# Five more own places, two buffers for the last chunks, and a first block by token tiles, in a three-block kernel on eight cores

## The chip, the cores and the metric

The program runs on all 8 cores of one Trainium2 chip. Each core has a copy of every input; no core sends anything to another. The metric is device microseconds of the slowest core, from the median of several executions. One execution was profiled; its traces are per core, and core 2 is its slowest. An engine is called here as the profile calls it: PE is TensorE, DVE is VectorE, ACT is ScalarE, POOL is GpSimd, SP is SyncE.

## The reference

256 tokens of width 1024 pass through three blocks. Cut to what is computed:

```python
def first_block(x, ...):                       # two layers, DEPTH = 2
    h = x
    for i in range(DEPTH):
        m = diff_attention(h, ...) if i == 0 else short_gated_conv(h, ...)
        h = layer_norm(ALPHA * h + m, ln1_g[i], ln1_b[i])
        h = layer_norm(ALPHA * h + swiglu(h, gate[i], up[i], down[i]), ln2_g[i], ln2_b[i])
    return h

def second_block(x, mem, ...):
    x = x + parallel_mixer(rms_norm_2(x), w_in, ...)         # mLSTM heads beside stick-breaking heads
    x = x + memory_cross_attention(rms_norm_2(x), rms_norm_2(mem), wq, wkv, wo)
    x = x + peer_ffn(rms_norm_2(x), peer_wq, subkeys, u, v)
    return rms_norm_2(x, final_norm_g)

def peer_ffn(h, wq, subkeys, u, v):
    q = (h @ wq).reshape(T, 8, 2, 128)
    s = einsum('thpc,hpnc->thpn', q, subkeys)                # 8 heads, two halves, 128 keys each
    s_top, i_top = top_k(s, 16)                              # per half
    cand = s_top[:, :, 0, :, None] + s_top[:, :, 1, None, :] # 256 candidates
    best, pos = top_k(cand, 16)                              # 16 experts of 16384
    gates = softmax(best)
    return einsum('ce,ced->cd', gelu(einsum('cd,ced->ce', x, u[experts])) * gates, v[experts])
```

Weights are float32: qkv is 1024 x 3072, the gated units 1024 x 2816 (gate, up) and 2816 x 1024 (down), the conv's two projections 1024 x 3072 and 1024 x 1024, `w_in` 1024 x 3592, the memory's key and value weights 1024 x 2048.

## The kernel before, in words

**Split products.** TensorE multiplies in a rounded format, so each float32 operand is taken as a high part and a low part, and each product is three matmuls: high by high, low by high, high by low (in the code `wH`, `wL` for weights, `xH`, `xL` for tokens).

**The stream.** All weights that every core needs for all 256 tokens come as 114 chunks of 1 MB (`STREAM`, line 59; NCH = 114), each 128 x 2048. In order: 12 of qkv with memory chunks among them, 4 of wo, 22 of gate/up and 11 of down for layer 0, 12 and 4 of the conv, 22 and 11 of layer 1's unit (93 to 103), two memory chunks (104, 105), and 8 of `w_in`, called win (106 to 113). For a chunk SyncE issues the load into `raw[n % 3]` (`fetch`, line 2218), ScalarE copies it to `wH[n % 3]` (line 1092), VectorE (line 1509) or GpSimd (line 2158, in 8 pieces of 256 columns) subtracts to get `wL[n % 3]`, and TensorE uses both. A chunk is split as one part, or as two of 1024 columns (`parts_of`). SyncE fetches into a raw buffer once both splits of the chunk three before are done; ScalarE overwrites a wH once TensorE is through with the chunk three before. Which chunks GpSimd takes `on_pool` (line 100) says: of win 109, 111 and 113; VectorE takes the other five.

**Own weights.** The third block is done by each core for its own 32 tokens, laid out in quads: 4 groups of 32 rows by 256 columns. Its weights are 27 chunks of 1 MB without a split (`OWN`: own 4, ownq 2, wout 4, xq 4, xo 4, pq0 4, pq1 4, sk 1). They go into places that other tensors have left: `PLACE` (line 76) gives each chunk its slot. Slots 0 to 3 lie where old token tensors were; slots from `BESIDE` = 4 on are the three raw buffers and the halves of the wH and wL buffers, free when the last chunk in them has been split (raw) or used (wH, wL). `fetch_own` (line 2228) waits for that. sk holds the subkeys, pq0 and pq1 the query weights of the first and second half of the PEER heads.

**Turning tokens.** Before a stage the natural layout (tokens on partitions) is turned by TensorE in four groups of four 128 x 128 transposes (`turn`). `quarters(use)` gives their order: token tile by token tile, or, for a `use` in `K_FIRST`, by halves of the contraction: both tiles of the first 512 columns, then both of the rest. `turned_half` gives the count that a matmul waits for. `T_GU0`, the first gate/up stage, isn't in `K_FIRST`.

**The start.** TensorE runs 10 idle matmuls on `junk`, turns tile 0 (two groups of 4, each with a semaphore), 3 idle matmuls, turns tile 1, 3 more, and then `first_block` (line 617), the 24 matmuls of the first chunk: for each half of the chunk both token tiles.

**The attention stage.** TensorE has a main line and a filler, `att_fill`, that the table FEED feeds in between. The filler holds `qk_turn` (turned queries and keys), `mem_turn` (the turned memory, `mH` and `mL`), the V blocks, and the memory matmuls `memory(i, bank)`: `mem_turn(0)` is the first half of the memory's turn. Memory matmuls take the banks 2 and 3 in turn, which V leaves (`V <- banks`, ScalarE's line 1182).

**The mixer stage and the tail.** While the win chunks are multiplied, the mLSTM and stick-breaking work of the own tokens is threaded between, by semaphores with named counts (`MIX_P`, `MIX_V`, `MIX_A`). Of the engines' queues the calls of `split(win + i + NS)` on ScalarE and VectorE set which chunks are split where. On VectorE the tap products of the own queries are L1901, the six `km` operations L1836. Then come cross attention, `linear` (line 863) over pq0, and the key scores of the PEER heads (line 1050). `route_first` (line 2025) finds the first 8 expert numbers of the first head half (`row`, L2023) from `sc`, ScalarE's copy of bank 6. GpSimd gathers 64 times 128 rows of 4 KB (L2209): 32 of u, 32 of v, in the order u0 .. u5, v0, u6, v1 and so on; `AHEAD` = 5 and `FLIGHT` = 6 order them, NB = 9 buffers each for u and v. Before the first it waits for the scores of both head halves:

```python
        e.wait_ge(s_mixp, MIX_P["f scores 1"])
        order = [g for c in range(CHOICES + AHEAD) for g in ((s_u, c), (s_v, c - AHEAD)) if 0 <= g[1] < CHOICES]
```

## Time and profile before

| what | value |
|---|---|
| runs | 863.19, 931.96, 863.73 us, median 863.73 |
| profiled execution, its own time | 862.76 us |
| span of its slowest core (2) | 861.5 us |
| spans of cores 0 to 7 | 858.4, 859.8, 861.5, 855.3, 858.2, 860.2, 851.8, 857.8 us |
| mean granted clock of cores 0 to 7 | 0.923, 0.927, 0.929, 0.929, 0.925, 0.927, 0.932, 0.933 |
| PE, PEld | 766.3 us (89%), 658.6 us (76%) |
| DVE, ACT, POOL | 465.8 us (54%), 374.7 us (43%), 212.5 us (25%) |
| read from HBM | 191.30 MB |
| chain that ended last, by engine | PE 71%, DMA 12%, DVE 8%, ACT 6% |
| DMA rate in the last six of 40 slices | 314, 322, 336, 313 and 229 GB/s behind one of 221 |

The own time (862.76) is 1.3 us longer than the span and 1.0 us shorter than the median of the runs. Busy shares are means over stages: in the slices of the page PE is at nine tenths from the second slice to the thirty-third, and at one to five in the last seven. A time with a line number, such as L502, is that of the instructions issued at this line.

### The profile page before, as it was taken

Reading aid. Unit: us, or ns where it says so; the run is one execution under the profiler, and the core shown is the slowest. Engines: PE = TensorE matmul, PEld = TensorE weight load, DVE = VectorE, ACT = ScalarE, POOL = GpSimd, SP = SyncE. Lnnn points to the kernel's source line nnn. Section 1 sums busy time; section 2 is a strip of 40 time slices with the busy share of each in tenths; the row PEclk is TensorE's granted clock in tenths of the full one; section 3 lists DMA queues with packets and bytes.
Section 4 is the critical chain, followed back from the end, with each engine's and each line's share of the span. In section 5 each row is a group of like instructions: output and inputs, shape, how many; then the busy total and the mean of one; then the engine's idle time right before and its main releaser. Section 6 shows DMA issues by size and latency. Waiting matters only on the chain.

```text
span 861.5 us, 13759 instructions; the slowest of 8 cores (851.8 to 861.5 us)
## 1 busy us (share of the span) xinstructions
PE 766.3 (89%) x5694; PEld 658.6 (76%) x5694; DVE 465.8 (54%) x716; ACT 374.7 (43%) x567; POOL 212.5 (25%) x268
## 2 busy tenths in 40 slices
PE   7999999999999999999999999999999999513334
PEld 4877787999999888999899999988898876200001
DVE  4546553855555545687575555554485812574332
ACT  4466878644444434534464444443373721000001
POOL 0098758400000004200140000000202420255552
PEclk8999999999999999999999999999999999855555
DMA  7957424775555554565557555568557989699996
GB/s 237 302 159 195 142 99 147 224 267 189 195 192 190 209 199 151 197 245 196 193 154 245 191 196 194 172 232 289 191 198 233 339 293 340 221 314 322 336 313 229
DMA packets 33055, 192.33 MB, mean 223 GB/s; under 512 B 3884, under 2 KB 4432, under 8 KB 14944
## 3 DMA queue, kind: packets, MB, share of 16 engines
q1 hardware_dynamic: 22032, 152.51, 52.0%
q0 software_dynamic: 10816, 38.87, 14.1%
q8 instruction: 45, 0.74, 0.4%
q14 instruction: 18, 0.15, 0.1%
q10 hardware_dynamic: 144, 0.07, 0.0%
HBM read 191.30 MB, written 0.13 MB: 222 GB/s over the span
## 4 chain that ended last, share of the span: by engine, by line
PE 71%; DMA 12%; DVE 8%; ACT 6%; issue 3%; POOL 1%; SPq 0%; DVEq 0%; POOLq 0%; ACTq 0%
PE banks L552 15%; PE banks L475 13%; PE banks L474 13%; PE banks L476 13%; PE banks L502 7%; DMA rows<-in_eu,row 5%; DMA rows<-in_ev,row 3%; DMA slot<-in_pq 2%; PE banks L533 2%; ACT wH L1092 2%; PE banks L863 1%; DMA h<-in_x 1%; PE banks L464 1%; ACT Sm L1214 1%; PE banks L455 1%
## 5 line engine op out<-in xcount | busy, mean ns | idle before, releaser
L2158 POOL TENSOR_TENSOR wL<-raw,wH 128x256 fp32r<-128x256 f32 x184 | 143.9, 820 | 536.2 <-ACT wH L1092 536.2
L1509 DVE TENSOR_TENSOR wL<-raw,wH 128x2048 fp32r<-128x2048 f32 (+1 forms) x92 | 205.9, 2244 | 128.5 <-ACT wH L1092 128.5
L1092 ACT ACTIVATE wH<-raw 128x2048 fp32r<-128x2048 f32 (+1 forms) x125 | 216.8, 1745 | 77.6 <-PE banks L552 62.8
L474 PE MATMUL banks<-xH,wH 128*128 128x256 f32 x872 | 242.4, 278 | 0.0
L475 PE MATMUL banks<-xL,wH 128*128 128x256 f32 x872 | 242.4, 278 | 0.0
L476 PE MATMUL banks<-xH,wL 128*128 128x256 f32 x872 | 242.4, 278 | 0.0
L474 PEld LDWEIGHTS banks<-xH,wH 128*128 128x128 f32 x872 | 165.2, 189 | 0.0
L475 PEld LDWEIGHTS banks<-xL,wH 128*128 128x128 f32 x872 | 163.7, 188 | 0.0
L476 PEld LDWEIGHTS banks<-xH,wL 128*128 128x128 f32 x872 | 163.7, 188 | 0.0
L1073 PE MATMUL banks<-rows,actm 128*32 128x256 f32 x256 | 34.6, 630 | 75.0 <-DMA rows<-in_ev,row 52.1
L1073 PEld LDWEIGHTS banks<-rows,actm 128*32 128x32 f32 x256 | 7.3, 140 | 101.8 <-issue 72.1
L2124 DVE SCALAR_TENSOR_TENSOR prod<-rows,banks 128x1024 f32<-128x1024 f32 x32 | 38.7, 1220 | 47.9 <-DMA rows<-in_eu,row 47.9
L1324 ACT ACTIVATE sg<-banks 128x256 f32<-128x256 f32 x44 | 17.0, 385 | 103.6 <-PE banks L476 103.6
L552 PE MATMUL banks<-wL,fH 128*128 128x512 f32 x184 | 56.7, 389 | 0.0
L552 PE MATMUL banks<-wH,fH 128*128 128x512 f32 x184 | 56.7, 389 | 0.0
L552 PE MATMUL banks<-wH,fL 128*128 128x512 f32 x184 | 56.6, 389 | 0.0
L552 PEld LDWEIGHTS banks<-wL,fH 128*128 128x128 f32 x184 | 34.5, 188 | 7.2
L552 PEld LDWEIGHTS banks<-wH,fL 128*128 128x128 f32 x184 | 34.5, 188 | 7.2
L1489 ACT ACTIVATE gel<-act 128x4 f32<-128x4 f32 x8 | 1.6, 205 | 87.5 <-DVE prod L2124 87.5
L2209 POOL DMA_INDIRECT rows<-in_eu,row x32 | 30.2, 944 | 38.4 <-PE banks L1050 16.7
L552 PEld LDWEIGHTS banks<-wH,fH 128*128 128x128 f32 x184 | 34.3, 188 | 6.9
L502 PE MATMUL banks<-wH,xH 128*128 128x512 f32 x88 | 35.3, 402 | 0.0
(423 smaller groups left out, 1189.5 us busy)
## 6 DMA issues: line engine op xcount, KB each, us to landing
raw<-in_gu SPq DMA_DIRECT2D x44, 1024.0 KB, 5.6
raw<-in_dn SPq DMA_DIRECT2D x22, 1024.0 KB, 5.7
raw<-in_cin SPq DMA_DIRECT2D x12, 1024.0 KB, 5.5
raw<-in_qkv SPq DMA_DIRECT2D x11, 1024.0 KB, 8.8
raw<-in_win SPq DMA_DIRECT2D x8, 1024.0 KB, 5.6
slot<-in_pq SPq DMA_DIRECT2D x8, 1024.0 KB, 16.6
gn<-in_gains POOLq DMA_DIRECT2D x10, 512.0 KB, 10.9
raw<-in_xk SPq DMA_DIRECT2D x4, 1024.0 KB, 6.2
```

Source lines behind the costliest of these rows:

```text
L474: e.matmul(o, wh[:, w0:w0 + P], H[:, k, :], start=k == 0, stop=False)
L475: e.matmul(o, wh[:, w0:w0 + P], L[:, k, :], start=False, stop=False)
L476: t = e.matmul(o, wl[:, w0:w0 + P], H[:, k, :], start=False, stop=k == KT - 1)
L502: r = e.matmul(ps[bank + t][:, :], l[:, k, ts], w[:, kk * 512:kk * 512 + 512], start=k == 0 and m == 0, stop=k == KT - 1 and m == 2)
L533: r = e.matmul(ps[b][:, :], l[:, 2 * c + kk, ts], w[:, w0:w0 + 512], start=False, stop=kk == 1 and m == 2)
L552: r = e.matmul(ps[b][:, :], l[:, 2 * c + kk, ts], w[:, w0:w0 + 512], start=begin and m == 0, stop=False)
L1073: r = e.matmul(ps[6][quarter(g), 0:QW], actm[:, c, :], vb[c % NB][:, QW * g:QW * g + QW], start=False, stop=c == CHOICES - 1)
L1092: e.activation(wH[n % NS][:, c], raw[n % NR][:, c], ACT.Copy).then_inc(s_hi, 1)
L1509: e.tensor_tensor(wL[n % NS][:, c], raw[n % NR][:, c], wH[n % NS][:, c].bitcast(F32), ALU.subtract).then_inc(s_lov, 1)
L2124: e.scalar_tensor_tensor(prod[c % 2][:, :].rearrange("p (g x) -> p g x", g=NQ), ub[c % NB][:, :].rearrange("p (g x) -> p g x", g=NQ), 1.0, ...
L2158: r = e.tensor_tensor(wL[n % NS][:, d], raw[n % NR][:, d], wH[n % NS][:, d].bitcast(F32), ALU.subtract)
L2209: e.indirect_dma_start(ub[c % NB][:, :], None, a["eu"], bass.IndirectOffsetOnAxis(ap=row[:, c:c + 1], axis=0)).then_inc(s_u[c % NB], 16)
```

## The change

What it does, in eight parts:

1. *Start.* `first_block` becomes `first_piece(kq, t)`: tile 0's first half runs ahead of the transposes of tile 1, and the three products come in the order high by high, low tokens by high, high by low weights.
2. *First gate/up stage.* `T_GU0` joins `K_FIRST`.
3. *Attention.* Memory matmuls take banks 0 and 1, with waits for the turned memory's low part there, not for V's copy; wo waits for banks in another order. `mem_turn(0)` stands behind a `yield`, not ahead of it.
4. *Two buffers for the last six chunks.* `raw_of(n)` gives raw, wH and wL of win chunks from the third on by `w % 2`, `raw_lap` the chunk before in the same. The last two chunks are split in two parts.
5. *Own places.* Three more: `LATE_V` and `LATE_K` (where the unit's hidden values were) and `MIXED`; the temporaries of the mixer are laid out anew. PLACE is written out. Of SyncE's order five own chunks go out in the down stage, two before the mixer's rows, three behind them.
6. *First route.* It reads bank 6 directly; ScalarE's copy to `sc` comes later, behind `s_found`.
7. *Gathers.* The wait for the second scores stands ahead of the second v gather, the ninth in the order.
8. *Buffers.* The gathers' `ub` and `vb` are dealt out anew, `qw` becomes `cq` in place, and PE waits for the first row numbers ahead of the residual of the PEER stage.

```diff
-LAST = [n % NR for n in range(NCH - NR, NCH)]
-SPLIT_PLACES = [BESIDE + i for i in LAST] + [BESIDE + NR + NS * m + i for i in LAST for m in range(2)]
-PLACE = [0, 1, 2, 3, 0, 1, 2, 3, 0, 1] + SPLIT_PLACES + [2, 3, 0, 1] + SPLIT_PLACES[:4]
-SLOTS = BESIDE + NR + 2 * NS
+LATE_K, LATE_V, MIXED = range(BESIDE + NR + 2 * NS, BESIDE + NR + 2 * NS + 3)
+PLACE = [LATE_V, LATE_K, 0, 1] + [2, 3] + [6, MIXED, 9, 12] + [0, 1, 2, 3] + [4, 5, 7, 10] + [8, 11, 9, 12] + [6, 0, 2, 3] + [1]
+SLOTS = MIXED + 1
...
-    return 2 if n < 2 or name in HALVES or (name in STEADY and i < 1) else 1
+    return 2 if n < 2 or n >= NCH - 2 or name in HALVES or (name in STEADY and i < 1) else 1
...
-K_FIRST = (T_CIN, T_GU1, T_WIN)
+K_FIRST = (T_GU0, T_CIN, T_GU1, T_WIN)
...
+def raw_of(n):
+    w = n - mixer(WIN[0])
+    return n % NR if w < 2 else w % 2
+
+def raw_lap(n):
+    before = [m for m in range(n) if raw_of(m) == raw_of(n)]
+    return len(before) + 1, before[-1] if before else None
...
-    ub, vb = rows_[:NB], rows_[NB:]
+    ub, vb = rows_[NB - 1:-1], rows_[-1:] + rows_[:NB - 1]
...
+        def first_piece(kq, t):
+            wh, wl = wH[0], wL[0]
+            ts = slice(t * P, t * P + P)
+            e.wait_ge(s_hi, HI[0] + kq + 1)
+            e.wait_ge(s_th, 4 * T_X + 2 * t + 1)
+            for m, (l, w) in enumerate(((xH, wh), (xL, wh), (xH, wl))):
+                if m == 1:
+                    e.wait_ge(s_tl, 4 * T_X + 2 * t + 1)
+                if m == 2:
+                    weights(0, kq)
+                for k in (2 * kq, 2 * kq + 1):
+                    r = e.matmul(ps[t][:, :], l[:, k, ts], w[:, k * 512:k * 512 + 512], start=m == 0 and k == 0, stop=False)
+            return r
...
+            if j == 0:
+                idle(3)
+            first_piece(0, j)
+        first_piece(1, 0)
+        first_piece(1, 1).then_inc(s_used, 1)
...
                 if i < 2:
-                    e.wait_ge(s_keep, 11 + i)
+                    e.wait_ge(s_tl, 4 * T_MEM + 3 + i)
                 else:
                     e.wait_ge(s_mem, i - 1)
-                yield from memory(i, 2 + i % 2, T_MEM if i == 0 else None)
+                yield from memory(i, i % 2, T_MEM if i == 0 else None)
...
+        e.wait_ge(s_idx, 1)
         for g in range(NQ):
             e.matmul(ps[6][quarter(g), 0:QW], ident[:, quarter(g)], hQ[:, :], start=True, stop=False)
...
             e.wait_ge(s_mixp, MIX_P[f"f scores {hd}"])
+            if hd == 0:
+                e.wait_ge(s_found, 1)
             e.activation(flat2(sc[:, 2 * hd:2 * hd + 2, :]), ps[(6, 5)[hd]][:, 0:QW], ACT.Copy).then_inc(s_sc, 1)
...
-            e.wait_ge(s_sc, 1)
-            t = [step(e.max(tv[:, i, 0:8], sc[:, i, :])) for i in range(2)]
+            e.wait_ge(s_mixp, MIX_P["f scores 0"])
+            found = [ps[6][:, i * P:i * P + P] for i in range(2)]
+            t = [step(e.max(tv[:, i, 0:8], found[i])) for i in range(2)]
...
-        e.wait_ge(s_mixp, MIX_P["f scores 1"])
...
+                if i == 1:
+                    e.wait_ge(s_mixp, MIX_P["f scores 1"])
                 few_in_flight(order.index((s_v, i)))
...
+            if early in (0, 2, 4, 6, 8):
+                fetch_own((2, 3, 4, 0, 1)[early // 2])
             fetch(n)
...
+        fetch_own(5)
+        fetch(first("win") + NR)
+        fetch_own(6)
+        fetch(first("win") + NR + 1)
...
-        for n in range(BESIDE, BESIDE + 2):
+        for n in range(7, 10):
             fetch_own(n)
-        for n in range(first("win") + NR + 3, NCH):
-            fetch(n)
+        fetch(NCH - 2)
+        for n in range(10, 12):
+            fetch_own(n)
+        fetch(NCH - 1)
```

SyncE's queue behind the small loads of gains, taps and bias. First before: `in_win` at L2224 are the three last chunks of the stream, the rest own chunks (raw0 to raw2 are the raw buffers, and slot4 to slot6 are these same buffers as places; slot15 below is MIXED).

```order
L2224 DMA raw0_51<-in_win 128x2048
L2240 DMA slot0_201<-in_ownq 128x2048
L2240 DMA slot1_202<-in_ownq 128x2048
L2224 DMA raw1_52<-in_win 128x2048
L2224 DMA raw2_58<-in_win 128x2048
L2240 DMA slot2_203<-in_wout 128x2048
L2240 DMA slot3_204<-in_wout 128x2048
L2240 DMA slot0_201<-in_wout 128x2048
L2240 DMA slot1_202<-in_wout 128x2048
L2240 DMA slot4_205<-in_xq 128x2048
```

And now:

```order
L2234 DMA raw1_52<-in_win 128x2048
L2257 DMA slot15_215<-in_wout 128x2048
L2257 DMA slot9_209<-in_wout 128x2048
L2257 DMA slot12_212<-in_wout 128x2048
L2234 DMA raw0_51<-in_win 128x2048
L2257 DMA slot0_200<-in_xq 128x2048
L2257 DMA slot1_201<-in_xq 128x2048
L2234 DMA raw1_52<-in_win 128x2048
L2257 DMA slot2_202<-in_xq 128x2048
L2257 DMA slot3_203<-in_xq 128x2048
L2257 DMA slot4_204<-in_xo 128x2048
L2257 DMA slot5_205<-in_xo 128x2048
```

Both own chunks of the queries' weights and one of wout are gone from this stretch, since they are issued ahead of it, and the last two chunks of the stream stand behind three and five own chunks, not behind two. From the second xo chunk on twelve loads stand behind the last chunk of the stream.

VectorE in the mixer stage, around the own queries' tap products. Before (wL2 is the low part of chunk 110, wL1 that of 112):

```order
L1873 COPY mOT_137<-banks 128x512
L1509 TENSOR_TENSOR wL2_64<-raw2_58,wH2_61 128x2048
L1877 COPY qsT_140<-banks 128x128
L1836 SCALAR_TENSOR_TENSOR km_121<-qp0_119,ct_114,km_121 128x256 x6
...
L1888 TENSOR_TENSOR gA_145<-selt_117,gO_118 4x128
L1836 SCALAR_TENSOR_TENSOR km_121<-qp1_120,ct_114,km_121 128x256 x6
L1896 SCALAR_TENSOR_TENSOR ze_147<-zs_146 128x512
L1901 TENSOR_TENSOR qw_157<-banks,cq_135 128x4x128 x2
L1904 SCALAR_TENSOR_TENSOR ze_147<-zs_146,ze_147 128x512
L1907 TENSOR_TENSOR ze_147<-ze_147,cst_70 128x256 x2
L1509 TENSOR_TENSOR wL1_63<-raw1_52,wH1_60 128x2048
```

And now (wL0 is first the low part of chunk 110, then that of 112 in two parts):

```order
L1882 COPY mOT_141<-banks 128x512
L1885 COPY qsT_144<-banks 128x128
L1845 SCALAR_TENSOR_TENSOR km_124<-qp0_120,ct_116,km_124 128x256 x6
...
L1896 TENSOR_TENSOR gA_149<-selt_119,gO_163 4x128
L1518 TENSOR_TENSOR wL0_62<-raw0_51,wH0_59 128x2048
L1845 SCALAR_TENSOR_TENSOR km_124<-qp1_121,ct_116,km_124 128x256 x6
L1904 SCALAR_TENSOR_TENSOR ze_151<-zs_150 128x512
L1909 TENSOR_TENSOR cq_139<-banks,cq_139 128x4x128 x2
L1912 SCALAR_TENSOR_TENSOR ze_151<-zs_150,ze_151 128x512
```

The low part of chunk 110 moved from ahead of the queries' copy to between `gA` and the second group of six `km` operations; that of chunk 112 moved behind `qmO` and `zs`.

TensorE at the start of the program (ident is the unit matrix of a transpose, h the tokens, wH_59 and wL_62 the first chunk's parts). Before:

```order
L614 MATMUL banks<-junk 128x512 x10
L464 MATMUL banks<-ident,h 128x128 x8
L614 MATMUL banks<-junk 128x512 x3
L464 MATMUL banks<-ident,h 128x128 x8
L614 MATMUL banks<-junk 128x512 x3
L629 MATMUL banks<-wH_59,xH 128x512 x2
L633 MATMUL banks<-wL_62,xH 128x512 x2
L637 MATMUL banks<-wH_59,xL 128x512 x2
```

And now:

```order
L626 MATMUL banks<-junk 128x512 x10
L476 MATMUL banks<-ident,h 128x128 x8
L626 MATMUL banks<-junk 128x512 x3
L640 MATMUL banks<-wH_59,xH 128x512 x2
L640 MATMUL banks<-wH_59,xL 128x512 x2
L640 MATMUL banks<-wL_62,xH 128x512 x2
L476 MATMUL banks<-ident,h 128x128 x8
L640 MATMUL banks<-wH_59,xH 128x512 x2
```

Six matmuls of the first chunk moved ahead of the second tile's transposes, and three idle matmuls are gone.

## Rows read from the trace of the kernel before

**Rows 1.** Windows of core 2: stretch, us, busy us of PE, PEld, DVE, ACT, POOL; clock, DMA, GB/s.

```profile
130.00:140.00 10.00, 9.28 (x50) 7.76 (x50) 4.15 (x10) 9.02 (x26) 8.54 (x12) 1.00 0.29 103
...
700.00:710.00 10.00, 9.33 (x115) 6.73 (x107) 2.58 (x11) 3.57 (x11) 0.00 (x0) 1.00 0.99 326
...
730.00:740.00 10.00, 7.31 (x104) 4.00 (x106) 1.57 (x5) 1.45 (x5) 0.14 (x1) 0.93 0.98 380
```

**Rows 2.** Timeline of core 2, tail: start, us, engine, line, operation [idle before <- releaser].

```profile
731.50 4.87 PE L863 MATMUL banks<-slot,xT 128*32 128x256 f32 x80 [0.40 <-DVE xT L1962]
...
740.99 1.08 PE L1050 MATMUL banks<-slot,qsubT 128*32 128x128 f32 x16
...
742.14 0.38 ACT L1484 ACTIVATE sc<-banks 128x256 f32<-128x256 f32 x1 [6.38 <-PE banks L1050]
...
745.60 0.17 DVE L2023 SCALAR_TENSOR_TENSOR row<-ei 128x8 uint32<-128x8 f32 x1
745.98 0.64 PE L1050 MATMUL banks<-slot,qsubT 128*32 128x128 f32 x16 [0.47 <-ACT qsubT L1482]
746.94 1.09 POOL L2209 DMA_INDIRECT rows<-in_eu,row  x1 [16.69 <-PE banks L1050]
```

**Rows 3.** Waits of core 2 from 43 to 166 us: waiter, releaser: us, times, longest.

```profile
PE banks L455 <- ACT V L1182: 1.8, 1, 1.8
```

**Rows 4.** Timeline of core 2, start.

```profile
10.43 1.23 DVE L1584 TENSOR_TENSOR wL<-raw,wH 128x1024 fp32r<-128x1024 f32 x1 [0.25 <-ACT wH L1165]
11.50 1.97 PE L464 MATMUL banks<-ident,h 128*128 128x128 f32 x8 [1.40 <-DMA h<-in_x]
14.19 1.22 PE L629 MATMUL banks<-wH,xH 128*128 128x512 f32 x2
...
20.30 0.39 PE L502 MATMUL banks<-wH,xH 128*128 128x512 f32 x1
```

**Rows 5.** Timeline of core 2: memory's low part, first xk matmul, first gate/up matmul.

```profile
93.66 1.29 DVE L1648 TENSOR_TENSOR mL<-banks,mH 128x512 fp32r<-128x512 f32 x2 [1.63 <-ACT mH L1207]
...
99.67 0.39 PE L455 MATMUL banks<-mH,wH 128*128 128x256 f32 x1 [1.78 <-ACT V L1182]
...
161.52 0.36 PE L455 MATMUL banks<-xH,wH 128*128 128x256 f32 x1
```

**Rows 6.** Windows from 100 to 110 us, core 2 first, then core 0.

```profile
100.00:110.00 10.00, 10.00 (x71) 9.25 (x70) 3.56 (x9) 6.80 (x22) 6.02 (x8) 0.83 0.43 118
...
100.00:110.00 10.00, 9.61 (x78) 8.80 (x79) 4.96 (x13) 8.06 (x27) 6.48 (x9) 1.00 0.31 108
```

**Rows 7.** Timeline of core 0: the same two matmuls, first row numbers, first gather.

```profile
100.39 0.38 PE L455 MATMUL banks<-mH,wH 128*128 128x256 f32 x1 [1.76 <-ACT V L1182]
...
160.85 0.36 PE L455 MATMUL banks<-xH,wH 128*128 128x256 f32 x1
...
739.23 0.17 DVE L2023 SCALAR_TENSOR_TENSOR row<-ei 128x8 uint32<-128x8 f32 x1
...
742.27 1.02 POOL L2209 DMA_INDIRECT rows<-in_eu,row  x1 [17.76 <-PE banks L1050]
```

**Rows 8.** Timeline of core 2, mixer stage.

```profile
671.78 8.56 POOL L2158 TENSOR_TENSOR wL<-raw,wH 128x256 fp32r<-128x256 f32 x8 [15.67 <-ACT wH L1092]
...
676.60 2.44 DVE L1836 SCALAR_TENSOR_TENSOR km<-qp,ct,km 128x256 f32<-128x256 f32 x6
...
682.14 1.08 PE L926 MATMUL banks<-qw,cst 64*32 64x128 f32 x32 [0.43 <-DVE qw L1901]
...
688.36 5.62 POOL L2158 TENSOR_TENSOR wL<-raw,wH 128x256 fp32r<-128x256 f32 x8 [8.02 <-ACT wH L1092]
```

**Rows 9.** Chain of waits of core 2 from 690 to 703: start, us, what.

```profile
694.37 5.51 PE banks L502 x24
699.88 0.58 PE banks L956 x32
```

**Rows 10.** The page's DMA issues: us from issue to landing.

```profile
raw<-in_win SPq DMA_DIRECT2D x8, 1024.0 KB, 5.6
```

More of the change, by code:

```diff
@@ L345, in build @@
     prod = [sb(f"prod{i}", [P, D], off=o) for i in range(2)]
-    wk = [sb(f"wk{i}", [P, TOPK * TOPK], off=o) for i in range(4)]
     o = [OS]
@@ L426, in build @@
     s_log, s_iob = (sem(n) for n in ("s_log", "s_iob"))
+    s_found = sem("s_found")
     def low(n):
@@ L1401, in scalar @@
         st_keys(1, 5)
-        split(win + 2 + NS)
         e.wait_ge(s_wused, own_first("own") + 4)
@@ L1406, in scalar @@
         ml_conv(0, 6)
-        split(win + 3 + NS)
+        split(win + 3 + 2)
         e.wait_ge(s_gv, GV_SUM)
@@ L1414, in scalar @@
         e.activation(zq[:, :, :], banks[:, 0:2, 0:S], ACT.Copy).then_inc(s_mixa, 1)
-        split(win + 4 + NS)
+        split(win + 4 + 2)
         e.wait_ge(s_mixp, MIX_P["logits"])
@@ L1428, in scalar @@
         e.activation(qmO[:, :], qmO[:, :], ACT.Silu).then_inc(s_qm, 1)
-        split(win + 5 + NS)
+        split(win + 5 + 2)
         exp_ln()
@@ L1436, in scalar @@
         keep_block(vs, 4, 7, mixer(2), s_vs)
+        split(win + 8)
         e.wait_ge(s_mixp, MIX_P["stick out"])
@@ L1889, in vector @@
         r.then_inc(s_mixv, 1)
-        split(win + 3 + NS)
+        split(win + 3 + 2)
         ml_conv(1)
@@ L1908, in vector @@
         r.then_inc(s_mixv, 1)
-        split(win + 4 + NS)
+        split(win + 4 + 2)
         e.wait_ge(s_mixp, MIX_P["taps"])
@@ L1919, in vector @@
         e.scalar_tensor_tensor(zf, ps[1], -1.0, zf, ALU.mult, ALU.add).then_inc(s_mixv, 1)
-        split(win + 5 + NS)
+        split(win + 5 + 2)
         e.wait_ge(s_mixp, MIX_P["gates"])
@@ L2232, in fetch_own @@
             elif PLACE[n] >= BESIDE:
-                m = NCH - NR + LAST.index((PLACE[n] - BESIDE) % NR)
-                if PLACE[n] < BESIDE + NR:
+                i_ = PLACE[n] - BESIDE
+                if PLACE[n] == MIXED:
+                    e.wait_ge(s_mixp, MIX_P["rows"])
+                elif PLACE[n] >= LATE_K:
+                    e.wait_ge(s_used, first("dn1") + 4)
+                elif i_ < NR:
+                    m = max(m for m in range(NCH) if raw_of(m) == i_)
                     e.wait_ge(s_hi, HI[m] + PARTS[m])
@@ L2238, in fetch_own @@
                 else:
+                    m = max(m for m in range(NCH) if raw_of(m) == (i_ - NR) % NS)
                     e.wait_ge(s_used, m + 1)
```

129 lines of the change are left out of this document (52 added, 77 removed).

## The prediction

> **What bounds the kernel now.** I read the spans of the cores first, then the page's chain and slices, then windows, waits and timeline of the two stretches in which TensorE is not simply full. From the first gate/up stage to the cross attention nothing but matmuls counts, and the change leaves them alone. Behind 719 us the picture turns. Loads of weights fill the DMA engines from 700 to 740 us (four windows of ten, 326, 333, 347 and 380 GB/s, mean 346), TensorE is busy 7.31 of 10 us in the last of them and its granted clock slips to 0.93 [rows 1]. Then the gathers of expert rows take the engines. So two things set the end: when the first gather is issued, and how long the gather stage is. On core 2, the slowest, the first gather goes out at 746.94 [rows 2] and the span ends at 861.5: 114.6 us. The gathers move 64 x 0.52 MB = 33.6 MB, 293 GB/s over all of it, so bandwidth holds the length, and only its start can move. Ahead of 163 us one idle stretch matters: 1.8 us in which the first matmul for xk waits for ScalarE's copy of V out of its bank [rows 3].
>
> **The change part by part** (core 2, the profiled execution).
>
> *First block by token tiles.* Now tile 1's transposes start at 11.50, VectorE has the low half of the first weights at 10.43 + 1.23 = 11.66, and the block's 24 matmuls stand from 14.19 to 20.30 [rows 4]. Six of them (tile 0, first half) move ahead of tile 1's transposes. They can start at 10.4, when wH is there, and the last two wait for 11.66. Tile 1's transposes slip to 12.5 if the clock is back at 2.4 GHz by then, to 13.0 if it is still at 1.2, where they take the 1.97 us of now. With ScalarE's and VectorE's copies behind them, each as long as now, the 24 end at 18.4 or at 19.75: -1.9 or -0.55. If the weights' second half, queued on ScalarE behind the later copies, is what ends the wait, +0.5. I take -0.9.
>
> *Banks of the memory matmuls.* xk and xv now write banks 0 and 1, which wait for VectorE's mL instead of ScalarE's V. mL ends at 93.66 + 1.29 = 94.95, before TensorE is free at 99.67 - 1.78 = 97.9 [rows 5], so all of the 1.8 us goes. The idle also costs clock: core 2 is granted 0.83 from 100 to 110 us, core 0 has 1.00 [rows 6], and from the first xk matmul to the first gate/up matmul core 0 takes 160.85 - 100.39 = 60.46 us, core 2 161.52 - 99.67 = 61.85 [rows 5, 7]. So 1.4 us more come back where the clock stays up, and time won at 100 us still stands at 160. Bounds 0 and -3.2; I take the 1.4 and most of the 1.8, -2.7. The move of `mem_turn(0)` behind a `yield` changes nothing: both steps belong to the same unit, and each engine's instructions stand as before.
>
> *First gate/up stage by halves.* The four groups of transposes stay ahead of the first matmul (161.52 [rows 5]) in TensorE's queue either way; ScalarE and VectorE have three pieces left behind the last h instead of two, but the first eight matmuls need only two of them. Working through both queues I find the first matmul 0.1 us later and short stalls between the halves gone. The second and third such stages already work so. Bounds +0.7 and -0.7, one VectorE piece each way; I take -0.1.
>
> *The win chunks on two buffers.* From the third on they alternate raw0/raw1 and wH0/wH1. Chunk 110 is now split on VectorE between gA and the second conv, not in idle time ahead: one piece of 2.3 us in front of the six km (676.60) and of the tap products, for which TensorE already waits 0.43 at 682.14 [rows 8]. The small operations just before it lose GpSimd as neighbour, whose chunk 111 moves from 671.78 to about 678, and may give 1.4 back. Bounds 0 and +2.3; I take +0.8. Chunk 113 is used soon after its buffer comes free: TensorE has done with 111 at 694.4, ScalarE has half of vs and the first half of the chunk to copy (1.8, an estimate), GpSimd's four pieces take 2.8 (5.62 for eight), ready at 699.0; the matmuls want it some 1 us behind 699.88 [rows 8, 9]. The second half is ready at 702.1 and wanted at 703.9. So no stall, with 1.9 us of cover. If the cover goes, it is a stall there and a delay of the loads as well (third rival).
>
> *The loads.* Five own chunks are loaded during the down stage and the first win chunks instead of behind them. But from xo's second chunk on the SyncE queue waits for the low part of 113, 702.1: its place is raw1. All ahead of it has landed by then, the queue runs dry, and 12 loads are still to come (three xo, four pq0, sk, four pq1). A load alone lands 5.6 us after its issue [rows 10]; each further one adds 1.05 MB / 346 GB/s = 3.03 us. Key scores 0 need the eleventh: 702.2 + 5.6 + 10 x 3.03 = 738.1. Before, that load let them go at 740.99, and they took 1.08 us where the second ones took 0.64 [rows 2]. Now they end at 738.8; with 0.2 for sk and pq1 crossing in the queue, 739.0 against 742.1: -3.1. TensorE alone would be there at 731.50 + 4.87 for its 80 instructions, 0.3 for the transposes, 0.9 for 16 more, 0.64: 738.2, so -4.0 is one bound, and 0 (the loads end as they did) the other. What is late next is again a load, but by less than 1 us.
> The HBM Reference of the Trainium skill (Specifications) says that two cores share a domain, with about 358 GB/s each, and that one alone gets more. The windows agree: 326 to 347 GB/s, and 380 in 730 to 740 [rows 1]. By the page's figure the ten further loads would take 29.3 instead of 30.3 us, an estimate.
>
> *The first route.* Four instructions read bank 6 directly, not ScalarE's copy of 0.38 us [rows 2]: -0.4. No row shows them with such a source. If it costs nothing, that stands; if each takes 0.1 more, which is the most by which operations of this size differ here, nothing is won. I take -0.3.
> "VectorE: DVE Perf Modes" in the Trainium skill (The TRN2 errata) puts a PSUM source at 120 fixed cycles against 58: 0.26 us for four instructions, an estimate, and the sum would be 0.2 us longer.
>
> *The first gather.* It waited for key scores 1 on TensorE; now only the ninth gather does. On core 2 the row numbers are ready at 745.77 and the gather goes at 746.94; on core 0 at 739.40 and 742.27 [rows 2, 7]. With 0.25 us from rows to gather that is -0.9 on core 2, -2.6 on core 0. TensorE's new wait for the first row numbers stands where it idles anyway. ScalarE's new wait (`s_found`) holds the copy of the second queries by up to 1 us, and behind it wait key scores 1 and the ninth gather, issued some 10 us later: nothing.
>
> *Sum:* -0.9 - 2.7 - 0.1 + 0.8 - 3.1 - 0.3 - 0.9 = -7.2. Own time 862.76 gives 855.6; the median of the runs shown is 863.73, 1.0 more, so 856.5. All good ends give -12.5, all bad ones +3.3.
>
> **The rivals.**
> *Loads still decide (859.9).* As many loads stand behind the low part of 113 as were left at that time before. If it comes 2.8 us later, GpSimd at the 1.07 us apiece of chunk 111 (8.56 for eight [rows 8]), 2.8 of the 3.1 go and 0.4 with the clock in a longer wait; the rest is -4.0, so 859.7. For it: the dry queue. Against it: nothing else runs on VectorE while 113 is split, as nothing did in the 5.62.
> *The early gain is eaten in the attention (859.2).* ScalarE is busy 9.02 of 10 us from 130 to 140 [rows 1]. If the stage runs at its pace, the -2.7 goes. Against it: core 0 kept its 1.4 us.
> *Two buffers are too few (867, slower).* One mechanism, chunk 113 landing late. SyncE issues it only when GpSimd has done with 111; at 1.07 us apiece that is 686.5, and with three own chunks wholly ahead it lands 5.6 + 9.1 = 14.7 us later, 701.2, not before 695.0 when ScalarE could take it: 6.2 late, and GpSimd's 2.8 more; the stall lowers the clock, 1.4. Total +10.4 against -7.2. It is slower than before when the low part of 113 comes over 7.2 us late. Against it: the three chunks go out at 678 and hold 9 us of bandwidth, so at 685 half of that is through.
> *Good ends (852.5).* Clock up early in the first block (-1.9), all 3.2 in the attention, nothing for the taps, no load wait (-4.0): -10.4; and core 2 may be slow by chance, the next core ends at 860.2. That gives 853.3 down to 852.
>
> **How the numbers follow.** Forecast 0.50 (854 to 859.2), loads decide 0.13, attention eats it 0.12, good ends 0.17, two buffers too few 0.08. The range is 851.5 to 862.5: it leaves out the slow case and a tail of the good one. The bound of 2%, about what a measurement of this kernel can tell from no change, is 17.3 us: faster by that much lies beyond every good end (0.02), slower needs the third rival's delay more than twice (0.02); 0.96 lies within.
>
> **What would show it.** Right: the first xk matmul without a wait, clock 1.00 from 100 to 110; the first block ends by 19.8; tap matmuls some 0.8 us further behind the stage's start; the low part of 113 about 2.2 us behind the stick out matmuls, and one long wait of SyncE for it; the first gather 0.3 us behind its rows, and again some 114 us to the end. Wrong: a TensorE wait for wL in the win stage, a gather stage that grows as it starts earlier, waits for pq of over 2 us.

## The result and the profile after

The changed kernel takes 859.66 us (median of four runs, 858.58 to 862.0). Against the runs of before its ratio is 0.996, 95% interval 0.9943 to 0.9976: 3.5 us faster (2.1 to 4.9). The forecast was 7.2 us faster, with a range of 851.5 to 862.5 around 856.5. The time lies in the range and the sign is right, but the gain is half of the forecast. Some runs are disturbed, with a lower granted clock on some cores: ratios leave them out, beside e5, e6, e12 and e13 the least run of before took 868 us or more (860 to 863 elsewhere), and of e13's profiled execution only cores 2 to 5 are read. e7, e8, e10, e11 and e12 have no ratio, so only their traces are read.

The profiled execution took 859.37 us, its span is 858.1 us. The spans first:

```profile
core 0: 858.1 us, clock 0.936
core 1: 852.7 us, clock 0.935
core 2: 857.0 us, clock 0.929
core 3: 851.2 us, clock 0.938
...
core 6: 847.0 us, clock 0.935
```

The slowest core is another one. Core 2, on which the forecast was worked out, went from 861.5 to 857.0, that is -4.5; the mean over the eight cores from 857.9 to 852.5, -5.4; core 0 from 858.4 to 858.1. Core 0 is late in a stretch that the forecast called safe. These are windows of TensorE on the changed kernel's core 0, then core 1 (stretch, us, busy us, number of matmuls, clock, DMA share, GB/s); the first window lies in the first gate/up stage, the second in the second one:

```profile
180.00:260.00 80.00, 80.00 (x681) 1.00 0.54 185
470.00:550.00 80.00, 80.00 (x682) 1.00 0.55 185
...
180.00:260.00 80.00, 80.00 (x708) 1.00 0.58 197
470.00:550.00 80.00, 80.00 (x709) 1.00 0.58 197
```

Same instructions, same granted clock, no idle time, and yet 4% fewer of them on core 0. The timeline of the two cores shows what differs, the distance from start to start (start, us, engine, line, operation):

```profile
199.95 0.28 PE L488 MATMUL banks<-xH,wL 128*128 128x256 f32 x1
200.07 0.28 PE L486 MATMUL banks<-xH,wH 128*128 128x256 f32 x1
200.18 0.28 PE L487 MATMUL banks<-xL,wH 128*128 128x256 f32 x1
200.30 0.28 PE L488 MATMUL banks<-xH,wL 128*128 128x256 f32 x1
...
199.78 0.28 PE L486 MATMUL banks<-xH,wH 128*128 128x256 f32 x1
199.90 0.28 PE L487 MATMUL banks<-xL,wH 128*128 128x256 f32 x1
200.01 0.28 PE L488 MATMUL banks<-xH,wL 128*128 128x256 f32 x1
200.12 0.28 PE L486 MATMUL banks<-xH,wH 128*128 128x256 f32 x1
```

Three matmuls take 0.35 us on core 0 and 0.34 on core 1; over the whole stage the distance is 117.8 ns against 113.3. A gate/up stage has one of these two paces from its first matmuls to its end, and the slower costs 4.7 us: from the first gate/up matmul to the first win matmul a core of the changed kernel takes 475.1 us with none of its two gate/up stages slow, 479.8 with one, 484.5 with both. The conv's input stage between them has the two paces too, 94.8 or 97.4 us long; in these two traces it is fast on every core, in the other fourteen slow on 18 of 112. Before, 1 of 16 stages was slow (core 2's second, which is why core 2 was the slowest); after, 4 of 16, two of them on core 0. The Trainium skill ("TensorE: Matmul & The Clock Gate", Back-to-back issue gap) gives an isolated gap of N / 2.4 GHz + 2.5 ns, an estimate of 109.2 ns for 256 columns; both measured paces lie above it.

Now the stretches of core 2, from which the sum was made. Timeline after, in the order of the tail:

```profile
727.63 4.52 PE L868 MATMUL banks<-slot,xT 128*32 128x256 f32 x80 [0.40 <-DVE xT L1970]
734.70 0.44 PE L476 MATMUL banks<-ident,qs 128*128 128x128 f32 x2 [2.55 <-DMA slot<-in_pq]
...
737.02 1.08 PE L1055 MATMUL banks<-slot,qsubT 128*32 128x128 f32 x16 [0.88 <-DMA slot<-in_pq]
...
738.17 0.50 DVE L2037 MAX8 tv<-banks 128x8 f32<-128x128 f32 x2 [2.31 <-PE banks L1055]
...
741.23 0.17 DVE L2031 SCALAR_TENSOR_TENSOR row<-ei 128x8 uint32<-128x8 f32 x1
...
741.68 1.02 POOL L2217 DMA_INDIRECT rows<-in_eu,row  x1 [15.30 <-DVE row L2031]
```

They answer to [rows 2]: the first key scores start at 737.02, not 740.99, but this stage began 3.5 us earlier as well, and TensorE still waits for pq, 2.55 and 0.88 us. The gather follows its row numbers by 0.45 - 0.17 = 0.28 us, as forecast. The start, answering to [rows 4]:

```profile
9.16 0.74 PE L640 MATMUL banks<-wH,xH 128*128 128x512 f32 x2 [1.93 <-ACT wH L1172]
...
10.99 1.03 PE L476 MATMUL banks<-ident,h 128*128 128x128 f32 x8
12.36 0.71 PE L640 MATMUL banks<-wH,xH 128*128 128x512 f32 x2 [0.34 <-ACT xH L1128]
...
17.95 0.50 PE L514 MATMUL banks<-wH,xH 128*128 128x512 f32 x1 [0.87 <-DVE wL L1518]
```

The first piece fits ahead of tile 1's transposes, and these run at a granted clock of 1.00 (1.03 us for eight, where they took 1.97 at 0.50), but then the second chunk isn't ready: TensorE waits 0.87 us for its low part. And the attention, answering to [rows 3]: first another row of the same view of before, waits of core 2 from 43 to 166 us, then the waits of the changed kernel from 85 to 165 us and the timeline row of the longest:

```profile
PE banks L464 <- ACT oF L1242: 0.7, 1, 0.7
...
PE banks L476 <- ACT oF L1249: 2.6, 3, 1.7
PE banks L476 <- DVE h L1583: 0.7, 1, 0.7
...
101.85 0.41 PE L476 MATMUL banks<-ident,Am 128*128 128x128 f32 x2 [1.72 <-ACT oF L1249]
```

The wait of 1.78 us for V at 99.67 [rows 5] is gone, and at 101.85 TensorE waits 1.72 us for ScalarE again, now for `oF`. Its waits for `oF` grew from 0.7 to 2.6 us, as much as the one for V had been. All eight cores show it: 1.8 us for V and 0.6 to 1.0 for `oF` before, none for V and 2.4 to 2.6 for `oF` after.

### The profile page after: what moved, and what is told of

It reads as the page before. It is cut to its first block, busy times and chain, and to the rows that moved or that the text cites. A ratio compares the mean times of both kernels' runs of the same rounds, so it can differ in the third digit from the quotient of the medians.

```text
span 858.1 us, 13760 instructions; the slowest of 8 cores (847.0 to 858.1 us)
## 1 busy us (share of the span) xinstructions
PE 765.0 (89%) x5691; PEld 659.1 (77%) x5691; DVE 466.6 (54%) x717; ACT 374.1 (44%) x569; POOL 212.3 (25%) x268
## 4 chain that ended last, share of the span: by engine, by line
PE 72%; DMA 9%; DVE 7%; ACT 5%; issue 4%; POOL 2%; SPq 0%; DVEq 0%; POOLq 0%; ACTq 0%
PE banks L564 17%; PE banks L486 13%; PE banks L487 13%; PE banks L488 13%; PE banks L514 7%; DMA rows<-in_ev,row 4%; DMA slot<-in_pq 2%; PE banks L545 2%; DMA rows<-in_eu,row 2%; ACT wH L1099 2%; DMA h<-in_x 1%; POOL rows L2225 1%; PE banks L868 1%; PE banks L476 1%; POOL rows L2217 1%
```

## The experiments

Two quantities are used for most of them, each the mean over the 8 cores of a difference of two timeline rows: from the first win matmul to the first gather (106.7 us before, 102.3 in the changed kernel), and the number of slow stages by windows as above.

**e1 and e3: the stages by tiles again.**

```diff
-K_FIRST = (T_GU0, T_CIN, T_GU1, T_WIN)
+K_FIRST = (T_CIN, T_GU1, T_WIN)
...
-K_FIRST = (T_GU0, T_CIN, T_GU1, T_WIN)
+K_FIRST = (T_CIN, T_WIN)
```

The first is e1, the second e3.

> The changed kernel with the first gate/up stage turned token tile by token tile again. Theory A (pace): in the traces of before and after, every gate/up stage runs its 256-column matmuls either at one per 113.3 ns or at one per 117.8 ns, drawn at the stage's first matmul and kept for its 120 us, which costs 4.7 us; the only thing that took the slow pace back was the blocked wait between the halves of the first chunk, and the change removed it. Then all 8 cores here have some 708 matmuls between 180 and 260 us, none 681, the first gate/up matmul comes within 0.5 us of the changed kernel's, and the slowest core is 2 to 3 us faster than the changed kernel: 0.993 of before, against 0.996. Theory B (chance): 3 of 8 cores slow in the change and 0 of 8 before are the same draw; then about as many of these 8 cores show 681 as in the changed kernel, and the time is 0.996. Theory C (the loads alone explain the miss): no change in the time from this edit, whatever the counts.

Ratio 0.9956 (0.9939 to 0.9974), 859.9 us: as the changed kernel. In the first gate/up stage 2 of 8 cores are slow, so tiles do not rule the slow pace out, as theory A had it.

> The changed kernel with both gate/up stages turned tile by tile. Theory A: 708 or 709 on all 8 cores in both windows (180 to 260 and 470 to 550 us), where one of 8 was slow in the second window in each of the two traces; the second stage starts 0.1 to 0.5 us later; the ratio to before is 0.990 to 0.994. Theory B: slow cores in both windows as in the changed kernel, ratio 0.996.

Ratio 0.9967 (0.9946 to 0.9989). One core slow in the first stage, three in the second: theory A in this strict form has fallen. A stage by tiles can be slow, and the second stage gains nothing from it.

**e2: the kernel before, with this part alone** (`T_GU0` added to its `K_FIRST`).

> The kernel before with this one part of the change, the first gate/up stage by halves. Theory A: two to four of 8 cores show 681 matmuls between 180 and 260 us where before shows 708 on all, and the slowest core is 0 to 4 us slower than before (ratio 1.000 to 1.005). Theory B: no more slow cores than before in this window, ratio 1.000. My prediction gave this part -0.1 us.

Ratio 1.0057 (1.0011 to 1.0103): slower by 0.1 to 1.0%. Three of 8 cores are slow in the first stage, where before has none. What is left of the idea is a matter of odds, so the first stage of every kernel was counted.

**e4, e5, e6, e9: something put into the stream.** In both gate/up stages, e4 lets TensorE wait for its own eighth matmul; e5 puts a 512-column matmul ahead of the first; e6 puts it, e9 one of 64 columns, behind the first twelve. Of e6:

```diff
                     e.matmul(o, wh[:, w0:w0 + P], L[:, k, :], start=False, stop=k == KT - 1)
+                if q == 0 and use in WIDE:
+                    e.matmul(ps[bank + 2][:, :], wh[:, 0:P], H[:, 0:2, :].rearrange("p a b -> p (a b)"), start=True, stop=True)
```

> The changed kernel, both gate/up stages by halves, but TensorE waits for its own eighth matmul of the stage before it goes on (one blocked wait of about 0.2 us in each stage). Theory A: the blocked wait draws the pace again or takes it back, so that the windows show 708 on nearly all cores, and the ratio to before is 0.991 to 0.995. If a blocked wait only draws again with the odds of a stage's start (8 slow of 32 so far), about two of 8 cores stay slow in each window and nothing is won. Theory B: as the changed kernel, plus 0.4 us.

> The changed kernel, and in both gate/up stages one matmul of 512 columns stands ahead of the first real one, so that the stage's 256-column matmuls follow a running instruction and not a blocked wait (its output is overwritten by the start of the bank). So far a stage of 256-column matmuls kept the pace of its first ones; a blocked wait of TensorE on its own result gave the slow pace on 10 of 16 stages. Theory A' (the pace is set by how TensorE resumes from a wait): the share of slow stages falls to 0 to 2 of 16, and the ratio to before to 0.990 to 0.994. Theory B (chance, no handle): 2 to 6 of 16 slow and 0.996 to 0.997.

> The same with the 512-column matmul behind the first twelve of the stage, with no wait there. If a longer instruction lets the weight loads get ahead and restores the fast pace, 0 or 1 of 16 stages is slow and the ratio 0.990 to 0.994; if only a wait draws the pace, the share stays as in the changed kernel (4 of 16) and the ratio 0.996; if it disturbs as the self-wait did, over half are slow and the ratio is above 1.000.

> As e6, where a 512-column matmul behind the first twelve made 15 of 16 stages slow, but with one of 64 columns. If any odd instruction in the stream brings the slow pace, 13 to 16 of 16 stages show 681 and the time is that of e6 (about 7 us over the changed kernel). If the length decides, and a short one lets TensorE fall into the fast pace, 0 to 1 of 16, and the slowest core is 2 to 4 us faster than the changed kernel's 859.7. By chance: 4 to 5 of 16.

Slow stages of 16: e4 10, e5 5, e6 14 (the expectation of e9 says 15, a miscount), e9 12. An odd matmul ahead of the stream (e5) changes nothing that shows. One odd matmul of 64 or 512 columns, or a wait, within the stream brings the slow pace in the second stage: 21 of 24 in e4, e6 and e9, against 19 of 84 with that stage by halves and untouched. In the first stage it is 15 of 24, hardly more than the 27 of 52 of that stage by halves without an edit (counted below). No edit was found that brings the fast pace. These windows are of e6 on core 2, one of its two stages that stayed fast, and its other stage:

```profile
180.00:260.00 80.00, 80.00 (x708) 1.00 0.57 197
470.00:550.00 80.00, 80.00 (x681) 1.00 0.54 185
```

The time follows: e4 has a ratio of 1.0024 (1.0003 to 1.0044), 5.5 us over the changed kernel's, and its cores take 481.7 us on the mean between the first gate/up and win matmuls against 477.5. e9 has 0.9984 (0.9941 to 1.0028), which alone would not tell it from the changed kernel, but its cores take 482.8 us between these matmuls: with one matmul of 64 columns in each of two stages they are 5.3 us longer. e5 (0.9879, 0.9769 to 0.9989) and e6 (0.9887, 0.9846 to 0.9928) stood beside slower runs of before; by themselves e5 took 861.5 to 866.9 us and e6 865.9 to 871.3.

**e7: the gathers wait as before.**

```diff
+        e.wait_ge(s_mixp, MIX_P["f scores 1"])
         order = [g for c in range(CHOICES + AHEAD) ...
...
-                if i == 1:
-                    e.wait_ge(s_mixp, MIX_P["f scores 1"])
```

> The changed kernel with the wait for the second key scores ahead of the first gather again. By my term (0.9 us on core 2, 2.6 on core 0 of before) the first gather comes 0.45 us behind its row numbers in the changed kernel, and here 1.3 to 3.5 us behind them, 2.2 on the mean of the cores (before: 1.34 to 4.07, mean 2.26); from the first gather to the end stays 112 to 116 us. Rival: the gathers are held by bandwidth that the last loads still take, so that the stage from gather to end shrinks by what the wait costs, and the end stays.

From the first win matmul to the first gather 105.35 us against 102.3; from the gather to the end 115.5, not shorter (114.1 in the changed kernel). Rows of e7 on core 2:

```profile
742.91 0.17 DVE L2031 SCALAR_TENSOR_TENSOR row<-ei 128x8 uint32<-128x8 f32 x1
...
744.71 1.02 POOL L2218 DMA_INDIRECT rows<-in_eu,row  x1 [16.86 <-PE banks L1055]
```

The gather again waits for TensorE's second scores, 1.80 - 0.17 = 1.6 us behind the row numbers, 2.4 on the mean of the cores against 0.3 in the changed kernel. The term holds, the rival falls. It is worth 2.1 us on the mean of the cores by this distance, and 2.7 by the one from the win matmul (102.7 is the mean of eight relatives of the changed kernel with the early gather).

**e8: the memory matmuls behind V again** (banks `2 + i % 2`, the waits of before).

> The changed kernel with the memory matmuls in banks 2 and 3 again, behind V's copies. By my term (2.7 us of 1.8 wait and 1.4 clock) the wait of 1.8 us at the first xk matmul is back on all cores, and from this matmul to the first gate/up matmul the mean over the cores grows by 0 to 1.4 us; the first gate/up matmul comes at 160.4 to 161.8 us on the mean of the cores, against 158.6 in the changed kernel. Rival (the early gain is eaten in the attention): it comes at 158.6 to 159.2 as well.

```profile
PE banks L467 <- ACT V L1189: 1.8, 1, 1.8
PE banks L476 <- ACT oF L1249: 1.0, 2, 0.7
```

The V wait is back, 1.8 us on every core, and the `oF` wait of core 2 falls from 2.6 to 1.0. From the second chunk's first matmul to the first gate/up matmul it is 140.8 us on the mean of the cores here, 140.8 in ten other runs that have this part (140.3 to 141.2), and 141.0 before: this part is worth nothing that shows. The first gate/up matmul comes at 159.5 us, below the 160.4 that the term wanted. The rival "the early gain is eaten in the attention" holds.

**e10: fewer bytes behind the win chunks.** It leaves out half of each chunk of pq1, the query weights of the second head half, so it computes something else.

```diff
+            c = slice(0, CW // 2 if name == "pq1" else CW)
-            e.dma_start(slots[PLACE[n]][:, :], a[name][i]) ...
+            e.dma_start(slots[PLACE[n]][:, c], a[name][i][:, c]) ...
```

> The changed kernel with only half of each of the four last loads (pq1; the second head half's queries use old data in the other half): 2.1 MB less behind the last win chunk. If the loads decide when the first key scores start (rival 'loads still decide'), the waits for pq at the first key scores, 1.8 to 3.4 us on the cores looked at, go, and the time from the first win matmul to the first gather falls from 102.3 us on the mean of the cores to 98.9 to 100.5. If TensorE decides, it stays at 102.3 within 0.3.

```profile
734.38 0.44 PE L476 MATMUL banks<-ident,qs 128*128 128x128 f32 x2
734.75 1.07 PE L868 MATMUL banks<-slot,xT 128*32 128x256 f32 x16
735.63 0.62 PE L1055 MATMUL banks<-slot,qsubT 128*32 128x128 f32 x16
```

No wait is left at these rows, the key scores run in 0.62 us, and the first gather comes 99.6 us behind the win matmul, within 0.15 of it on every core. So the loads decide on all cores, by 2.7 us on the mean. But not sk, the chunk that the key scores read: on core 2 of the changed kernel it landed at 727.3, before TensorE was through with pq0. In `linear` for pq1 the first key scores stand behind the wait for pq1's third chunk, which they don't read, and the transposes of the first queries behind that for its second:

```python
        linear("pq1", 3, of_quad(xT), before=[(2, lambda: turn_queries(0)), (4, lambda: key_scores(0))])
```

So the order of TensorE's instructions holds them as much as the loads do. No run moves them ahead of these waits.

**e11: the first block as before.**

> The changed kernel with the first block as before. By my term (-0.9) the second chunk's first matmul comes at 19.3 to 20.2 us on the mean of the cores, against 18.2 to 18.9 in the runs with the new start. Rival: the start is bound by ScalarE and VectorE and stays at 18.5. The pace windows of this run and of e10 are two more draws of the changed kernel's stages.

Second chunk at 18.9 us, where 19.3 to 20.2 was expected. But when the program's first loads land differs by 3 us between cores, so the better measure is the distance from tile 1's transposes to the second chunk: 8.5 us here, 8.9 before and 8.8 in e2, 6.5 in the changed kernel and 6.5 to 7.5 in its relatives. The transposes themselves come later when a piece stands ahead of them (11.1 us before, 11.8 after). Taken straight, the second chunk comes at 18.7 us on the mean of the thirteen runs with the new start, and at 19.5 on that of the three without: -0.8, about as forecast.

**e12, e13, e14: the last low part on VectorE, and the change again.** e12 and e14 are one kernel:

```diff
-    if (name, i) in (MEMORY[-1], ("win", WIN[0]), ("win", WIN[1])):
+    if (name, i) in (MEMORY[-1], ("win", WIN[0]), ("win", WIN[1]), ("win", WIN[-1])):
...
         e.tensor_copy(qO[:, :], ps[3][:, 384:512]).then_inc(s_turned, 1)
+        split(win + 8)
...
-K_FIRST = (T_GU0, T_CIN, T_GU1, T_WIN)
+K_FIRST = (T_CIN, T_GU1, T_WIN)
```

> The changed kernel with two edits: the low part of chunk 113, which SyncE's queue waits for, is made by VectorE (idle from 690.8 to 697.3 us on core 2) and not by GpSimd (5.6 us), and the first gate/up stage is by tiles again. If the loads decide and this low part holds them, it is ready 3.3 us sooner behind the win stage's start (56 us, not 59.6, on core 2), SyncE's wait for it shrinks by as much, and the first gather comes at 99.3 to 100.8 us behind the first win matmul on the mean of the cores, against 102.3 to 103.0; with fewer slow stages the ratio to before is 0.989 to 0.993. If the queue's dry stretch is filled anyway (bandwidth alone), 102.3 stays and the ratio is that of e1, 0.9956.

> The changed kernel itself once more, beside e12 on one chip. Of the first gate/up stages by halves, untouched otherwise, 23 of 48 were slow so far (before with that part alone, the change, e7, e8, e10, e11: 3, 3, 5, 2, 5, 5 of 8), by tiles 3 of 24 (before 0, e1 2, e3 1). If the order of the transposes sets these odds: 2 to 6 of 8 here and 0 to 2 of 8 in e12. If it was chance: both alike. Ratio to before 0.996, 3 to 6 us behind e12.

> The kernel of e12 once more, since the runs of before on that chip gave no comparison. From e12: the first gather 101.4 us behind the first win matmul on the mean of the cores (102.3 to 103.0 in the changed kernel's relatives), so 1.1 us; from the first gate/up stage by tiles, where 3 of 32 stages were slow against 27 of 52 by halves, 4.7 us x 0.4 = 1.9 us on the mean of the cores. If both reach the slowest core, the ratio to before is 0.992 to 0.994; if the slowest core is set by the draws of the other stages and the gather stage, 0.995 to 0.997. In the window 180 to 260 us 0 to 2 of 8 cores are slow.

The first gather comes 101.4 us behind the win matmul in e12 and 101.2 in e14: 0.9 to 1.5 us better than the 102.3 of the changed kernel and the 102.7 of its relatives, where 1.5 to 3.7 was expected. SyncE issues the first of the last twelve loads 3.3 us sooner behind the win matmul (56.5 against 59.8 us, mean of the cores), but it lands 8.6 us behind its issue, not 6.0, since loads issued ahead of it are still under way, and the next ten take 32.1 us in both. So of the 3.3 us only what the engines had idled was to be won. A wait for TensorE follows, whose last win chunks hold the other places (waits of SyncE's queue in e12, core 2), but the same wait is 4.0 us in the changed kernel, and in e12 the three loads ahead of it were still landing when it ended:

```profile
SPq L2258 <- PE banks L514: 6.3, 2, 5.0
```

e13 took 864.7 us at the least, with a ratio of 0.9965 (0.9825 to 1.0105). e14's ratio is 0.9887 (0.981 to 0.9963); its fastest run, 855.64 us, is the lowest of all. That this kernel beats the changed one isn't shown: the two intervals overlap, and in the profiled executions the mean of its cores was 857.2 and 854.2 us (e12, e14) against 852.5.

*The count.* First gate/up stage, nothing put into it: by halves 3 slow (e2), 3 (change), 5 (e7), 2 (e8), 5 (e10), 5 (e11) of 8 each, and 4 of 4 in e13: 27 of 52. By tiles: 0 (before), 2 (e1), 1 (e3), 0 (e12), 1 (e14) of 8: 4 of 40. So in this stage the order of the transposes sets the odds, 52% against 10%. It isn't the order alone: the second gate/up stage, by halves in the same kernels, was slow on 19 of 84 cores, and by tiles (e3) on 3 of 8. Nor need the cores of one trace be independent draws. What in TensorE does it stays open.

## Why the gain was half of the forecast

On core 2 the banks of the memory matmuls and the loads gave 1.1 of the 5.8 us that they were to give, and the pace of the gate/up stages, which had no term, made another core the slowest. The terms, the forecast beside core 2 and the mean of the cores (traces of before and after):

| stretch | forecast | core 2 | mean |
|---|---|---|---|
| to the second chunk | -0.9 | -2.4 | -1.7 |
| to the first gate/up matmul | -2.8 | -1.0 | -0.6 |
| to the first win matmul | 0 | -0.1 | +1.6 |
| win stage, to the stick out matmuls | +0.8 | -0.4 | -0.3 |
| to the first key scores | -3.1 | -0.1 | -1.6 |
| to the first gather | -1.2 | -1.3 | -2.5 |
| to the end | 0 | +0.8 | -0.3 |

*First block.* Right in size on the mean over all runs (-0.8, e11). Core 2's 2.4 is more than the good end of the bounds (-1.9), since its transposes also came 0.5 us earlier by the load.

*Banks of the memory matmuls.* The step that failed first. I saw that the stall goes and that nothing else in the bank's chain was late, but did not ask what ScalarE owes next, though the view of before that showed the wait for V had one for `oF` as well. With one of ScalarE's outputs out of TensorE's path the next one is late, 1.72 for 1.78 us, and e8 turns it back. I had this as a rival with 0.12, by ScalarE's 9.02 of 10 us at 130 to 140 [rows 1], and set against it that core 0 kept its 1.4 us. That argument compared two clocks, not two waits. The clock part of the term isn't borne out either: core 2 is granted 1.00 from 100 to 110 us in the change, where it had 0.83 [rows 6], yet the stretch from the first xk matmul to the first gate/up matmul grew from 61.8 to 62.8 us.

*First gate/up stage by halves.* The term of -0.1 left out the pace. The stage's matmuls were right in my sum, the pace they keep wasn't in it. By the odds it is 0.42 x 4.7 = 2.0 us more on the mean of the cores. What it costs the slowest core is not settled: e2 has it alone and is 1 to 9 us slower than before (1.0057), while e1, which takes the part back, is no faster than the change (0.9956 against 0.996, with some 2 us to either side).

*Win chunks.* Bounds 0 and +2.3, taken +0.8; it is -0.4. TensorE's wait of 0.43 for the tap products is gone; the piece of 2.27 us on VectorE costs nothing, since `km` was ready in time. The low part of chunk 113 is complete at 692.04 + 5.61 = 697.65, 1.7 us behind the stick out matmuls (forecast 2.2), and no wait of TensorE for it is left:

```profile
692.04 5.61 POOL L2167 TENSOR_TENSOR wL<-raw,wH 128x256 fp32r<-128x256 f32 x8 [9.27 <-ACT wH L1099]
```

*The loads.* The largest miss on core 2: -0.1 for -3.1. The rival "loads still decide" (0.13) came true in its effect, and the waits for pq of over 2 us are there (2.55), which the prediction named as a sign of being wrong. Its mechanism didn't: GpSimd's pieces took 0.70 us each, not 1.07, and the low part of 113 was not late. Two stretches of core 2 (columns as in [rows 1]):

```profile
695.00:700.00 5.00, 5.00 (x60) 3.60 (x58) 1.66 (x8) 1.09 (x4) 2.65 (x4) 1.00 0.68 254
700.00:735.00 35.00, 29.91 (x400) 19.72 (x398) 6.18 (x17) 5.94 (x19) 0.14 (x1) 1.00 0.99 330
```

Then three loads of the same core, each with its line, its issue (the first or last start) and the us to its landing: the last xo chunk ahead of the long wait, the first behind it, and the third of pq1, for which TensorE holds the key scores:

```profile
L2257 SPq DMA_DIRECT2D slot<-in_xo x1: 328/328/328, 686.8 to 686.8; - x1
...
DMA to landing us min/median/max: 13.7/13.7/13.7
...
L2257 SPq DMA_DIRECT2D slot<-in_xo x1: 327/327/327, 697.7 to 697.7; - x1
...
DMA to landing us min/median/max: 6.8/6.8/6.8
...
L2257 SPq DMA_DIRECT2D slot<-in_pq x1: 712/712/712, 714.3 to 714.3; - x1
...
DMA to landing us min/median/max: 22.6/22.6/22.6
```

The sum had the queue dry at the low part of 113, the first of the twelve loads landing 5.6 us behind its issue, and 3.03 us for each further one. With the measured 697.7 that is 733.6; the eleventh landed at 714.3 + 22.6 = 737.0. The queue slowed down (254 GB/s) but wasn't dry: the xo chunk of 686.8 was under way until 700.4, and the first of the twelve took 6.8 us, 1.2 more than a load alone. The next ten came 3.25 us apart, 2.2 us more in all; 3.03 went by the 346 GB/s of four windows of before with the 380 of the last among them, and the window here has 330. They landed in the order of their issue. Before, core 2 issued the first of its last twelve loads 58.4 us behind the first win matmul and had the eleventh 41.0 us later; now it is 59.7 and 39.3. The mean of the cores has 58.3 and 41.4 before, 59.8 and 38.1 after: the later issue took 1.4 us of the 3.3 that the emptier queue gave. The 358 GB/s of the Trainium skill (HBM Reference, Specifications) would have been further off than 346: over these 35 us the trace has 330.

*First route.* With bank 6 as their source the two MAX8 take 0.50 us, where before they took 0.49 from `sc`, so none of the extra cost that I allowed (up to 0.1 each) is there: -0.4 for -0.3. The 120 fixed cycles for a PSUM source against 58 that the Trainium skill gives ("VectorE: DVE Perf Modes", The TRN2 errata) are not seen in this operation. The row of before:

```profile
742.56 0.49 DVE L2028 MAX8 tv<-sc 128x8 f32<-128x128 f32 x2 [2.71 <-ACT sc L1484]
```

*First gather.* Right: -0.9 on core 2, where the distance from row numbers to gather went from 1.2 to 0.3 us. I took core 2's share because core 2 was the slowest, but it had the smallest of all: before, this distance was 1.2 to 3.9 us, 2.1 on the mean, and 2.4 in e7.

*The slowest core.* The sum was made for one core, and core 2 was the slowest for a reason that I took as part of the program: its second gate/up stage ran 4.7 us slow, the others' didn't. I had noted that "core 2 may be slow by chance", but put it into the good ends only. It works the other way as well: a core that draws slow stages can become the slowest, as core 0 did with two. With 4.7 us taken off for each slow stage the mean of the cores goes from 857.3 to 850.1, which is -7.1. That it comes near the forecast is luck, since first block and gather gave more there and banks and loads less.

*The bounds.* The prediction's -12.5 and +3.3 need bounds for the gather that it doesn't give: with the 0.9 taken for it the good ends add up to -11.1 and the bad ones to +2.6. The measured time lies between them either way.

## What to carry to other kernels

A stall that ends with a busy engine's output is worth only what that engine's next output leaves: list the next two things that it owes before counting the gain. On several cores without communication, find out why the slowest core is the slowest (compare stage lengths across cores in the same trace) before a sum is made for it; a difference that sits in one stage of one core may be a draw and not a cost of the program. When a queue of loads decides, take its rate from the landings in the middle of it, look at what is still under way where you call it dry, and check in the code whether the waiting instruction reads what it waits for.

## What the runs showed of the hardware

A stream of matmuls with 256 columns, each with its own weights, has two stable paces at a granted clock of 1.00: 113.3 and 117.8 ns from start to start. In the gate/up stages it is taken up within the first ten matmuls behind a wait and holds for a thousand of them; in the conv's input stage it changed on the way on a few cores (in e14 on core 1: 91 matmuls from 352 to 362 us, 87 from 372 to 382). With nothing put into the stage, 4 of 40 first gate/up stages were slow with their tokens turned by tiles, 27 of 52 by halves; of the second, by halves, 19 of 84. An odd matmul of 64 or 512 columns behind the first twelve, or a wait on an own result behind the first eight, made 21 of 24 second stages slow. The 512-column matmuls of the down stages show 89 or 90 per 20 us on all cores of before, after and e6 (290 to 310 and 575 to 595 us).

A queue of 1 MB loads with all eight cores at it landed one every 3.2 us, on the mean of the cores before (31.8 us for ten) and after (32.1).
